# Value products of four attention units in one burst, and a later schedule for the first layer's modulation steps

### What does this kernel compute?

```python
def attend_blocks(q, k, v, sink):          # branch A, latent tokens: keys = 512 latent + 128 context
    def one_block(qi):
        s = jnp.einsum('bkgqd,bksd->bkgqs', qi, k).astype(F32) * (HD ** -0.5)
        p = softmax_with_sink(s, sink)
        return jnp.einsum('bkgqs,bksd->bkgqd', p.astype(v.dtype), v)
    o = lax.map(one_block, qb)

def attend_band(q, k, v, kc, vc, sink):    # branch C: a band of up to 3 key tiles + context
    ...
    o = (jnp.einsum('bkgnqs,bknsd->bkgnqd', p[..., :nband], vband)
         + jnp.einsum('bkgnqs,bksd->bkgnqd', p[..., nband:], vc))

for l in range(DEPTH):
    mod_ctx = jax.nn.silu(c_ctx) @ w_mod[l] + b_mod[l]       # shift, scale, gate: 3 * 1024 columns
    mod_lat = (jax.nn.silu(c) @ w_mod[l] + b_mod[l])[:, None, :]
```

### What does the change do?

All value matmuls of a group now stand in its first step (`part == 0`): 20 in branch A, up to 16 in branch C. The completion signal of the group moves there too. The 24 modulation steps of the first layer's branch C were at steps 1, 3 to 14, 16 to 18, 20 to 22 and 24 to 28; they are now at 1, 4 and 7 to 28. Those of the second layer stay.

```diff
-MOD_AT = ((1, *range(3, 15), 16, 17, 18, 20, 21, 22, 24, 25, 26, 27, 28), (2, 4, 6, 8, 10, 12, 14, 16))
+MOD_AT = ((1, 4, *range(7, 29)), (2, 4, 6, 8, 10, 12, 14, 16))
...
-                        if br == "A":
-                            parts = ((T, 0, 1), (), (2, 3), ())[part]
-                        else:
-                            parts = ((T, 0), (), (1, 2), ())[part]
+                        parts = (T, *range(4 if br == "A" else 3)) if part == 0 else ()
+                        last = (0, 3 if br == "A" else 2)
                         for i in parts:
...
-                                               start=(b == T), stop=(part == 2 and i == parts[-1]))
-                        if part == 2:
+                                               start=(b == T), stop=((part, i) == last))
+                        if part == last[0]:
                             mm.then_inc(*(full(key) if hh else (pv_group[l], 1)))
```

### What does the profiler show before the change?

The page is one execution under the profiler, slowest core; times in us unless marked ns, Lnnn a source line. Parts: engine busy times, 40 slices in busy tenths (PEclk is TensorE's granted clock), DMA queues, the critical chain, the costliest instruction groups (busy, mean ns, idle before and its releaser), DMA issues.

```text
span 1548.1 us, 22424 instructions
## 1 busy us (share of the span) xinstructions
PE 1513.9 (98%) x8995; PEld 1248.4 (81%) x8995; DVE 730.8 (47%) x1403; ACT 464.4 (30%) x1035; POOL 643.8 (42%) x573
## 2 busy tenths in 40 slices
PE   8999999999999999999999999999999999999997
PEld 6798788886788887788878977889768888778886
DVE  5596700646423333622497584126571136261257
ACT  1246710146310123411144485012661003242010
POOL 3551045720245453155773400556204554423562
PEclk9999999999999999999999999999999999999999
DMA  9421022327222222024431100223301221211421
GB/s 337 118 72 29 1 58 79 102 76 234 81 71 69 69 68 64 27 80 178 126 123 41 53 20 15 68 82 85 111 27 56 81 82 55 69 48 50 168 82 69
DMA packets 80488, 128.71 MB, mean 83 GB/s; under 512 B 16445, under 2 KB 29185, under 8 KB 80385
## 3 DMA queue, kind: packets, MB, share of 16 engines
q1 hardware_dynamic: 78144, 122.03, 25.7%
q10 hardware_dynamic: 2240, 5.24, 0.9%
HBM read 120.96 MB, written 6.30 MB: 82 GB/s over the span
## 4 chain that ended last, share of the span: by engine, by line
PE 83%; DVE 8%; POOL 4%; issue 2%; ACT 2%; DMA 1%; POOLq 0%; DVEq 0%; SPq 0%; ACTq 0%
PE pb L1057 56%; PE pb L1202 5%; PE pb L1326 4%; PE pb L1277 3%; PE pb L1082 3%; PE pb L1245 2%; PE pb L1001 1%; PE pb L1252 1%; PE pb L1507 1%; PE pb L1370 1%; DVE ks L2173 1%; POOL wsp L883 1%; POOL slot_T L883 1%; DMA raw<-in_w_mod 1%; DVE xh L2684 0%
## 5 line engine op out<-in xcount | busy, mean ns | idle before, releaser
L1057 PE MATMUL pb<-wsp,act_T 128*128 128x512 f32 x3048 | 713.2, 391 | 3.0 <-DVE act_T L2112 1.7
L1057 PEld LDWEIGHTS pb<-wsp,act_T 128*128 128x128 f32 x3048 | 568.1, 188 | 127.3 <-issue 7.1
L880 POOL CAST wsp<-raw 128x1024 fp32r<-128x1024 f32 x128 | 136.5, 1067 | 676.6 <-PE pb L1057 588.8
L883 POOL TENSOR_TENSOR wsp<-raw,wsp 128x512 fp32r<-128x512 f32 x268 | 360.3, 1365 | 10.3
L1057 PE MATMUL pb<-wsp,yT 128*128 128x512 f32 x720 | 165.7, 389 | 0.0
L1057 PEld LDWEIGHTS pb<-wsp,yT 128*128 128x128 f32 x720 | 135.0, 188 | 27.9
L2636 DVE SCALAR_TENSOR_TENSOR mt<-tg,pb 128x512 f32<-128x512 f32 x40 | 27.4, 686 | 216.6 <-PE pb L1057 215.8
L1938 ACT ACTIVATE tg<-pb 128x512 f32<-128x512 f32 x60 | 35.9, 599 | 275.9 <-PE pb L1057 275.9
L1277 PE MATMUL pb<-ident,pr 128*128 128x128 f32 x480 | 73.4, 273 | 2.2 <-ACT pT L1819 1.6
L2335 DVE TENSOR_SCALAR pr<-pr,rden 128x640 f32<-128x640 f32 (+2 forms) x128 | 69.0, 539 | 4.6
L2636 DVE SCALAR_TENSOR_TENSOR merged<-tg,pb 128x512 f32<-128x512 f32 x20 | 13.7, 687 | 119.9 <-PE pb L1057 119.9
(11 more groups left out here) (303 smaller groups left out, 1963.1 us busy)
## 6 DMA issues: line engine op xcount, KB each, us to landing
raw<-in_w_in SPq DMA_DIRECT2D x112, 512.0 KB, 3.6
raw<-in_w_mod SPq DMA_DIRECT2D x32, 512.0 KB, 4.7
raw<-in_w_branch SPq DMA_DIRECT2D x24, 512.0 KB, 3.6
raw<-in_w_out SPq DMA_DIRECT2D x16, 512.0 KB, 3.7
stage<-in_w_mod SPq DMA_DIRECT2D x28, 256.0 KB, 7.3
raw<-in_w_in SPq DMA_DIRECT2D x16, 256.0 KB, 5.0
xh<-in_x_sample SPq DMA_DIRECT2D x6, 512.0 KB, 5.9
out<-xh ACTq DMA_DIRECT2D x5, 512.0 KB, 3.0
```

Source lines behind the costliest of these rows:

```text
L880: pool.tensor_copy(hi, raw[:, p % 3, :, 0:width]).then_inc(raw_hi, 1)
L883: ins = pool.tensor_tensor(lo[:, j, :], raw[:, p % 3, j, 0:width], hi[:, j, :].bitcast(F32), ALU.subtract)
L1057: mm = pe.matmul(dst, lhs(a, k, t), w[:, wa, j, 0:width], start=(k == 0 and n == 0), stop=(i == count - 1 and j == 1 and n == 2))
```

### How long did it take before?

| | |
|---|---|
| median of 3 runs | 1551.23 us (1550.96 to 1551.58) |
| the profiled execution's own time | 1549.91 us |
| its span | 1548.1 us |
| TensorE matmuls busy | 1513.9 us, 98% of the span |
| VectorE, ScalarE, GpSimd busy | 730.8, 464.4, 643.8 us |
| granted TensorE clock, mean | 0.999 |
| line 1326 (values) in the chain that ended last | 4% of the span |
| line 1277 (transposes), line 1245 (scores of A) in it | 3%, 2% |

### Faster or slower?

Run time went up by 0.56%.

The kernel became slower: 1559.74 us (median of 4 runs, 1558.53 to 1561.47) against 1551.40 us (4 runs of the kernel before), a ratio of 1.0056 with a 95% interval of 1.0044 to 1.0067. That is +8.3 us where +1.3 us was forecast, and outside the range given.

The account below looks back on a forecast made before the run. The prediction took TensorE's own time, plus new waits in its queue, to bound both attention sweeps. It summed +3.0 - 1.7 - 1.5 + 1.5 = +1.3 us, predicting 1552.5 us, range 1546.5 to 1557.5 us.

Parts of the forecast that it names:

- Branch A, groups in mid sweep: Branch A, 12 mid-sweep groups: merging exposes a wait for the first scores' exponential, net +0.35 us each.
- the fixed 0.29 us: Branch A's second value burst: 0.15 us fixed plus 0.14 us for going into it, saved per group by merging.
- Branch A, the four groups at the ends: Branch A, the 4 groups at the sweep ends: merging changes each by -0.29 us.
- +3.0 forecast: Branch A's sum over its mid-sweep and end groups: about +3.0 us.
- Branch C: scores have three buffers, so merging only saves: Branch C: about 0.15 us saved for each of 16 groups, less 0.14 us for five modulation steps: -1.7 us.
- The waits for modulation weights: Branch C, first layer: three waits, 3.2 us, go, but early steps run at VectorE's pace: -1.5 us.
- New waits for loads in runs of steps without a burst: Branch C, three steps in a row without a burst: loads land late, some 0.3 us five times, +1.5 us.
- The prediction's two figures, 4.7 and 4.1 us: Branch C weight loads: 4.7 us to land, against about 4.1 us between a buffer's release and its next use.

### Why was the prediction wrong?

The main cause of the measured +8.3 us (ratio 1.0056) is branch A's scores waiting for ScalarE's exponential. The scores have two buffers, so the third call behind a burst needs the first one's exponential done, and the fourth the second one's. Before, TensorE did the second value burst, 1.01 us, in just that time; in one burst of 20 matmuls nothing stands there. Merging branch A alone cost 8.9 us (ratio 1.0054). Moving the second burst one step earlier, at its old length, cost 8.8 us. Halving the exponential (0.44 us instead of 0.80) brought the price of merging A down to 1.9 us.

Point by point. A cycle is four steps of the pipeline, from one group's burst to the next; a stage is one sweep of one branch in one layer.

- *Branch A, groups in mid sweep: one burst saves the fixed 0.29 us but opens a wait, net +0.35 us each.* The mechanism was right, and the size for four of six cycles in each layer, which grew from about 7.39 us to 7.76 or 7.77 us. In the other two ScalarE has to round the output y, 0.62 us, ahead of a copy and the next exponential, and the fourth scores call waits too: from about 7.41 us to 8.28 us, +0.87 us. The prediction looked at one exponential of one cycle and not at the job that comes once in two groups. Over both layers the mid cycles cost 8 x 0.38 + 4 x 0.87 = 6.5 us, where 4.2 us were counted.
- *Branch A, the four groups at the ends: a gain of 0.29 us each.* These are the seventh and eighth of each layer, and they lost. The eighth had nothing to gain, as its 20 matmuls already stood together before. The seventh lost its second burst from the sweep's tail, where TensorE waits for ScalarE's last copies, and that wait grew from 0.82 to 1.42 us. The eighth group's burst in the first layer, first in the kernel before, then in the one after:

```profile
187.60 0.65 PE L1326 MATMUL pb<-pT,cached 128*64 128x256 f32 x4 [0.82 <-ACT pT L1814]
188.06 1.93 PE L1326 MATMUL pb<-pT,kvt 128*64 128x256 f32 x16
```

```profile
191.54 0.65 PE L1324 MATMUL pb<-pT,cached 128*64 128x256 f32 x4 [1.42 <-ACT pT L1812]
```

  From the seventh group's first burst to this one it took 7.09 us before (180.51 to 187.60) and 7.63 us after (183.91 to 191.54): +0.54 us a layer instead of -0.58. This and the point before make A +7.55 us in the traces, against +3.0 forecast.
- *Branch C: scores have three buffers, so merging only saves, -1.7 us.* This step failed outright. With the modulation moved in both kernels, the one with C merged was 1.7 us slower (1551.47 against 1549.73 us). In the second layer the steps from 17 on have no modulation work, and with one burst three steps in a row have no work of TensorE but scores and transposes. What waits there is not the scores but the transposes, which have two PSUM banks and need ScalarE's copy out of them. This is read from the waits; no run gave the transposes another bank. The waits of TensorE for these copies in the second layer's C stage, before and then after:

```profile
PE pb L1277 <- ACT pT L1819: 1.6, 6, 0.4
PE pb L1326 <- ACT pT L1819: 0.4, 1, 0.4
```

```profile
PE pb L1277 <- ACT pT L1817: 4.3, 10, 0.7
PE pb L1324 <- ACT pT L1817: 1.2, 1, 1.2
```

  The stage took 2.75 us more. In the first layer, where the modulation products stand in those steps, the stage took 1.8 us less. With C merged and its modulation moved, and A left alone, the two nearly cancel: ratio 1.0004.
- *The waits for modulation weights, 3.2 us, go, at a price in early waits: -1.5 us.* Right in kind: 0.3 us are left. Moving the steps alone gave -1.5 us (0.9989, 0.9979 to 0.9998), at the edge of what can be told, and the one trace of it doesn't show the gain.
- *New waits for loads in runs of steps without a burst, five times 0.3 us, +1.5 us.* They didn't come: 0.3 us of matmul waits for loads in the whole stage. The time from issue to landing is still 4.6 us in the median. The prediction's two figures, 4.7 and 4.1 us, differ by 0.6 us and not 0.3, and none of its rows gives the 4.1.

So the forecast of +1.3 us lacked 4.5 us in A and 2.6 us in C, and it was luck that it did not lack more: the waits for loads that never came had been counted with +1.5 us. Both gaps come from the same fault: a burst was priced by its fixed cost of 0.15 to 0.29 us, and the waits that it covered were looked for in one place only.

The Trainium skill says on the page "Perfetto Trace Analysis", section "Optimization Strategy", that the same gap repeating on the engine that should be saturated can mean that there is too little SBUF or PSUM for the next tile; here the trace agrees, with 0.33 us of idle time at the same scores call of every full cycle, and A's eight banks are all in use (four for scores, two for transposes, one for the fifth key tile's transposes, one for the output). Its section "Matmul Optimizations" advises that matmuls "execute back-to-back in batches", because the engine scales its power with its use; here the granted clock was 0.999 before the change and after it, so there was nothing to win by that, and gathering branch A's bursts alone cost 8.9 us.

### What carries over to other kernels?

When a pipeline's buffers are few, work of the busy engine that stands between two uses of a buffer is what hides the other engines; before gathering it, compare, for each use of a buffer, when the other engine gives it back with when the busy engine would come to it, over a whole period of the schedule (here two groups, eight steps), and not over one step. A fixed cost per burst (0.29 us here) is worth paying where the burst covers a wait that is longer. If bursts are gathered, something else has to go where they stood, as the modulation products stand in the first layer's branch C.

### What did the runs show of the hardware?

- A matmul that waits for its buffer pays more than the idle time that its row shows. In the kernel after, the timeline shows 0.33 us before the third scores call, but the call starts 0.54 us later than without a wait (156.98 against 155.27 + 1.17 = 156.44). Without a wait a scores call starts before the recorded end of the transposes ahead of it (155.27 against 154.91 + 0.60 = 155.51), and a call that waits loses this overlap. In the run with the shorter exponential the matmul shows no idle time at all, and its weight load shows 0.21 us of waiting; the distance between the calls, 1.35 us against 1.17, tells the cost.
- ScalarE did its queue in program order: a rounding of 0.62 us and a copy behind it held up an exponential that TensorE waited for. The exponential depends on neither, and the row maximum that it needs was there at 157.22 us. The page "TensorE: Matmul & The Clock Gate" of the Trainium skill, section "Architectural detail: the array is 16× 32×32, not 1× 128×128", states that ScalarE's queue is strict first in, first out; the trace agrees, with the exponential at 157.80 behind the rounding at 156.81 and the copy at 157.32.
